# Hybrid decoder block on eight cores: order of VectorE work and of half projection groups in differential attention, a third retention buffer

### Which function is being tuned?

```python
x = x + 0.5 * swiglu_ffn(rms_norm(x, g_ffn1), w_ffn1_in, w_ffn1_out)
h = rms_norm(x, g_mix)
rq, rk, rv, rg, dq, dk, dv, mq, gates = split(h @ w_in)
...
# retention: 4 heads, 16 chunks of 128 rows, value width 512
ret = rms_norm(retention(rq, rk, rv, positions)) * silu(rg)
# differential attention: 8 heads, two maps of 64, causal
dqn, dkn = rms_norm(dq, g_diff_q), rms_norm(dk, g_diff_k)
p = softmax(causal(dqn @ dkn.T / 8))          # per head and map
dif = (p[:, :, 0] - lam * p[:, :, 1]) @ dv
dif = rms_norm(dif, g_diff_out) * (1 - lam_init)
...
y = gt0 * (ret @ w_br_ret) + gt1 * (dif @ w_br_diff) + gt2 * (mo @ w_br_mem)
x = x + y @ w_o
x = x + 0.5 * swiglu_ffn(rms_norm(x, g_ffn2), w_ffn2_in, w_ffn2_out)
```

### What does the change do?

VectorE's order in an attention block becomes: copies of projections, normalisation of older query/key groups (before a copy only where both use the same buffer), pieces of finished tiles, copies of finished queries. The pieces of a tile are spread over the three blocks after the one that finished it, two mixes with the ratio, two mixes with the sum, four scalings. TensorE makes the half groups between the two value products of a block. Three instead of two query/key pairs of head 0 are projected in the prelude, in another order. Retention has three result buffers. Two sums of the mixer's norm (third and fourth sequence quarter), until now in the first retention step, move: one to the end of the first SwiGLU, one later in the step.

```diff
@@ -146,15 +146,15 @@
 def att_pre():
 
     dv = [("dv", 0, c, 0) for c in range(16)]
-    qk = [[("qk", 0, t, w) for w in (1, 0)] for t in range(2)]
-    return dv[:10] + qk[0] + dv[10:12] + qk[1] + dv[12:]
+    qk = [[("qk", 0, t, w) for w in (1, 0)] for t in range(3)]
+    return dv[:8] + qk[0] + dv[8:10] + qk[1] + dv[10:12] + qk[2] + dv[12:]
 
 
 def att_groups(h):
 
     qk = [[("qk", h + 1, t, 1), ("qk", h + 1, t, 0)] for t in range(NT)] if h < 7 else []
     if h == 0:
-        return [("qk", 0, t, w) for t in (2, 3) for w in (1, 0)] + sum(qk, [])
+        return [("qk", 0, 3, w) for w in (1, 0)] + sum(qk, [])
     if h < 4:
         lo, hi = ((0, 5), (5, 10), (10, 16))[h - 1]
         dv = [("dv", 1, c, 0) for c in range(lo, hi)]
@@ -176,7 +176,7 @@
         n, given = len(todo), 0
         for j in range(18):
             b = h * 18 + j
-            goal = min(n, 2 * j + 2) if h == 0 and j < 4 else min(n, -(-n * (j + 1) // 18))
+            goal = min(n, 2 * j + 2) if h == 0 and j < 2 else min(n, -(-n * (j + 1) // 18))
             while todo and given < goal and len(fill[b]) < 2:
                 u, i = todo[0]
                 if i == 0:
@@ -410,7 +410,7 @@
         sgR = L.many("sgR", 2, 4 * TT, BF16)
         Tm = L.many("Tm", 5, TT, F32)
         stbf = L.many("stbf", 4, TT, BF16)
-        rets = L.many("rets", 2, TT, BF16)
+        rets = L.many("rets", 3, TT, BF16)
         junk = L.one("junk", TT, BF16)
         sD = L.many("sD", 2, TT, BF16)
         keep = L.one("keep_sb", 192, F32)
@@ -776,6 +776,8 @@
                 if tag == "f1" and b == 5:
                     if 8 * t + c + 2 in MIX_ONES:
                         dve_mix_sum(MIX_ONES[8 * t + c + 2])
+                    if 8 * t + c == 28:
+                        dve_mix_sum(2)
                     if 14 <= 8 * t + c < 22:
                         dve_h("mix", 0, 8 * t + c - 14)
                 continue
@@ -968,7 +970,7 @@
         for u in range(NU):
             for i in range(12):
                 pe_ret_proj(u, i)
-                if u == 0 and i in (1, 6):
+                if u == 0 and i in (1, 8):
                     pe_ones("mix", 2 if i == 1 else 3, 0)
                 if u and i == 0:
                     pe_ret_scores(u - 1)
@@ -1059,9 +1061,10 @@
 
     def dve_ret_chunk(u, c):
         col, p = (u * 4 + c) % 8, u % 2
-        if u or c >= 2:
-            dve.wait_ge(*sp_flip.at("RT", *((u, c - 2) if c >= 2 else (u - 1, c + 2))))
-        dve.scalar_tensor_tensor(out=rets[c % 2][:, :], in0=bk(3 + c % 2), scalar=ssq[:, col:col + 1],
+        n = u * 4 + c
+        if n >= 3:
+            dve.wait_ge(*sp_flip.at("RT", *divmod(n - 3, 4)))
+        dve.scalar_tensor_tensor(out=rets[n % 3][:, :], in0=bk(3 + c % 2), scalar=ssq[:, col:col + 1],
                                  in1=sgR[p][:, c * TT:(c + 1) * TT], op0=ALU.mult, op1=ALU.mult)._wait_ge(
             *r_ss.at(u, c, 2)).then_inc(*r_ts.up(u, c))
 
@@ -1070,8 +1073,8 @@
         for u in range(NU):
             for i in range(12):
                 dve_ret_proj(u, i)
-                if u == 0 and i in (0, 4):
-                    dve_mix_sum(2 if i == 0 else 3)
+                if u == 0 and i == 6:
+                    dve_mix_sum(3)
                 if u < 3 and 2 <= i < 10:
                     dve_h("mix", u + 1, i - 2)
                 if u and i == 0:
@@ -1098,7 +1101,7 @@
         h, t = divmod(u, 4)
         o = (t * 16 + h * 4 + c) * TT
         sp.wait_ge(*r_ts.at(u, c))
-        flip(RT[:, o:o + TT].rearrange("p (e q) -> p e q", e=4), rets[c % 2][:, :], "RT", u, c)
+        flip(RT[:, o:o + TT].rearrange("p (e q) -> p e q", e=4), rets[(u * 4 + c) % 3][:, :], "RT", u, c)
 
     def sp_ret():
         for u in range(NU):
@@ -1532,7 +1535,7 @@
 
     PRE, (FILL, FEND) = att_pre(), att_fill()
 
-    ENDED = {b: [u for u in FEND if FEND[u] == b] for b in range(-3, NBLK + 4)}
+    ENDED = {b: [u for u in FEND if FEND[u] == b] for b in range(-4, NBLK + 4)}
     FORDER = PRE + list(FEND)
     FBANK = {u: 4 + n % 4 for n, u in enumerate(PRE)}
     FBANK.update((u, 6 + n % 2) for n, u in enumerate(FEND))
@@ -1655,10 +1658,12 @@
         for b in range(NBLK + 1):
             if b < NBLK:
                 pe_att_scores(b)
-            for n in (2 * b - 2, 2 * b - 1) if b else ():
-                pe_att_pv(n)
+            if b:
+                pe_att_pv(2 * b - 2)
             for u, half in FILL[b] if b < NBLK else ():
                 pe_att_proj(u, half)
+            if b:
+                pe_att_pv(2 * b - 1)
             for u in ENDED[b - 1]:
                 if u[0] == "qk":
                     pe_att_norm(u)
@@ -1706,10 +1711,10 @@
             for u in ENDED[b - 1]:
                 if u[0] == "qk":
                     act_att_ln(u)
-            for h, t in TAIL_ACT.get(b, ()):
+            for h, t in DONE[b - 2]:
                 act_att_tail(h, t)
-        for b in sorted(x for x in TAIL_ACT if x > NBLK):
-            for h, t in TAIL_ACT[b]:
+        for b in range(NBLK + 1, NBLK + 3):
+            for h, t in DONE[b - 2]:
                 act_att_tail(h, t)
 
     def dve_att_copy(u):
@@ -1746,9 +1751,6 @@
             dve.wait_ge(*d_dn.at(*TILES[x - 2], 3))
         dve.tensor_copy(out=r4[:, (qt % 2) * 2 + q, :], in_=bk(4 + q)[:, 0:258])._wait_ge(
             *d_pv.at(h, qt, q)).then_inc(*d_u.up(h, qt, q))
-
-
-    PIECES = ("ratio",) + tuple(f"mix{i}" for i in range(4)) + ("sum",) + tuple(f"out{i}" for i in range(4))
 
     def dve_att_piece(h, t, what):
         x = TILES.index((h, t))
@@ -1782,29 +1784,23 @@
                                      in1=gdo[:, :], op0=ALU.mult, op1=ALU.mult)._wait_ge(
                 *d_ta.at(h, t, 1)).then_inc(*d_dn.up(h, t, i))
 
-    def att_tails():
-
...
-    TAILS = att_tails()
-    TAIL_ACT = {b: [(h, t) for h, t, w in got if w == "sum"] for b, got in TAILS.items()}
-    TAIL_ACT = {b: x for b, x in TAIL_ACT.items() if x}
+
+    DONE = {b: [] for b in range(-3, NBLK + 4)}
+    for n, (h, qt, p) in enumerate(PAIRS):
+        if p == qt and qt % 2 == 1:
+            DONE[n // 2 + 1].append((h, qt // 2))
+
+    def dve_att_tail(b):
+
+        for h, t in DONE[b - 3]:
+            for i in range(4):
+                dve_att_piece(h, t, f"out{i}")
+        for h, t in DONE[b - 2]:
+            for what in ("mix2", "mix3", "sum"):
+                dve_att_piece(h, t, what)
+        for h, t in DONE[b - 1]:
+            for what in ("ratio", "mix0", "mix1"):
+                dve_att_piece(h, t, what)
 
     def dve_att():
         for g in range(2):
@@ -1814,21 +1810,21 @@
             if j >= 3 and PRE[j - 3][0] == "qk":
                 dve_att_normed(PRE[j - 3])
         for b in range(NBLK + 1):
-            for u in ENDED[b - 3]:
-                if u[0] == "qk":
-                    dve_att_normed(u)
+            made = [u for u in ENDED[b - 3] if u[0] == "qk"]
             for u in ENDED[b - 1]:
+                if made and u[0] == "qk" and QK.index(u) == QK.index(made[0]) + 2:
+                    dve_att_normed(made.pop(0))
                 dve_att_copy(u)
+            for u in made:
+                dve_att_normed(u)
+            dve_att_tail(b)
             for n in (2 * b - 2, 2 * b - 1) if b else ():
                 h, qt, p = PAIRS[n]
                 if p == qt:
                     for q in range(2):
                         dve_att_out(h, qt, q)
-            for piece in TAILS[b]:
-                dve_att_piece(*piece)
-        for b in range(NBLK + 1, len(TAILS)):
-            for piece in TAILS[b]:
-                dve_att_piece(*piece)
+        for b in range(NBLK + 1, NBLK + 4):
+            dve_att_tail(b)
 
     def pool_att_square(u):
         i = QK.index(u)
```

### What does the profiler show before the change?

The page is one execution under the profiler, slowest core; times in us unless marked ns, Lnnn a source line. Parts: engine busy times, 40 slices in busy tenths (PEclk is TensorE's granted clock), DMA queues, the critical chain, the costliest instruction groups (busy, mean ns, idle before and its releaser), DMA issues.

```text
span 2422.8 us, 36768 instructions; the slowest of 8 cores (2414.9 to 2422.8 us)
## 1 busy us (share of the span) xinstructions
PE 2335.2 (96%) x13314; PEld 1122.7 (46%) x13314; DVE 1210.5 (50%) x2360; ACT 1014.3 (42%) x1695; POOL 138.7 (6%) x165
## 2 busy tenths in 40 slices
PE   8999999999999999999999999988889999999999
PEld 3444444444444444444444555554454444444444
DVE  5655555566555552113444666666554574443344
ACT  4201111456677775226611777777761231111100
POOL 0000000310000000000000211111100000000000
PEclk9999999999999999999999999999999999999999
DMA  8313231354241533232122100210024412211213
GB/s 219 63 24 55 40 53 18 109 115 72 43 83 32 86 57 70 44 66 49 35 36 35 26 10 12 43 28 10 10 47 104 105 27 53 42 29 35 52 27 131
DMA packets 86506, 132.85 MB, mean 55 GB/s; under 512 B 71616, under 2 KB 72000, under 8 KB 74816
## 3 DMA queue, kind: packets, MB, share of 16 engines
q0 software_dynamic: 10512, 75.50, 18.0%
q1 hardware_dynamic: 75824, 55.00, 8.7%
HBM read 172.43 MB, written 16.78 MB: 78 GB/s over the span
## 4 chain that ended last, share of the span: by engine, by line
PE 85%; DVE 5%; ACT 4%; issue 3%; DMA 2%; POOL 1%; SPq 0%; DVEq 0%; POOLq 0%; ACTq 0%
PE pw L671 25%; PE pw L649 12%; PE pw L1184 9%; PE pw L923 9%; PE pw L1161 6%; PE pw L921 4%; PE pw L1637 3%; PE pw L1395 2%; PE pw L1878 2%; PE pw L1572 2%; ACT ET L1696 2%; PE pw L1568 2%; PE pw L1604 2%; DMA RT<-rets 1%; DVE dU L1747 1%
## 5 line engine op out<-in xcount | busy, mean ns | idle before, releaser
L671 PE MATMUL pw<-hT,wbuf 128*128 128x512 bf16 x2816 | 655.8, 380 | 3.7 <-DVE hT L575 3.2
L671 PEld LDWEIGHTS pw<-hT,wbuf 128*128 128x128 bf16 x2816 | 275.7, 98 | 337.9 <-issue 7.7
L689 ACT ACTIVATE sgf<-pw 128x512 f32<-128x512 f32 x176 | 104.9, 597 | 736.8 <-PE pw L671 736.7
L649 PE MATMUL pw<-uu,wbuf 128*128 128x512 bf16 x1408 | 348.9, 379 | 0.0
L923 PE MATMUL pw<-wbuf,hT 128*128 128x512 bf16 x1024 | 235.4, 384 | 8.7 <-DVE Tm L1040 4.6
L1696 ACT ACTIVATE ET<-pw 128x1024 bf16<-128x1024 f32 x224 | 219.8, 1019 | 30.3 <-PE pw L1604 29.2
L751 DVE TENSOR_TENSOR uu<-pw,sgf 128x512 bf16<-128x512 f32 x176 | 121.5, 691 | 221.6 <-PE pw L671 221.5
L649 PEld LDWEIGHTS pw<-uu,wbuf 128*128 128x128 bf16 x1408 | 137.7, 98 | 165.9 <-issue 0.8
L1637 PE MATMUL pw<-Vd,ET 128*128 128x129 bf16 x2176 | 159.2, 221 | 24.1 <-DVE dU L1747 22.2
L774 DVE SCALAR_TENSOR_TENSOR xT<-pw,xT 128x512 f32<-128x512 f32 x192 | 130.4, 689 | 100.6 <-PE pw L649 97.6
L1161 PE MATMUL pw<-hT,wbuf 128*128 128x512 bf16 x704 | 166.3, 379 | 0.0
(11 more groups left out here) (169 smaller groups left out, 2684.8 us busy)
## 6 DMA issues: line engine op xcount, KB each, us to landing
wbuf<-w_in POOLq DMA_DIRECT2D x26, 1024.0 KB, 11.1
wbuf<-w_ffn_in POOLq DMA_DIRECT2D x21, 1024.0 KB, 9.8
wbuf<-w_ffn_out POOLq DMA_DIRECT2D x10, 1024.0 KB, 9.2
xT<-x SPq DMA_DIRECT2D x8, 1024.0 KB, 14.0
xs<-xT SPq DMA_DIRECT2D x4, 2048.0 KB, 8.0
wbuf<-w_br_ret POOLq DMA_DIRECT2D x4, 1024.0 KB, 10.2
wbuf<-w_mem_kv POOLq DMA_DIRECT2D x4, 1024.0 KB, 9.5
x2l<-xs SPq DMA_DIRECT2D x2, 2048.0 KB, 16.3
```

The costliest lines, as they stand in the source:

```text
L649: mm = pe.matmul(bk(bank), lhsT=wt[:, r * 1024 + c * 128:r * 1024 + (c + 1) * 128], rhs=uu[uu_slot(*u)][:, :], start=r == 0, stop=r == len ...
L671: mm = pe.matmul(bk(bank_), lhsT=wt[:, o:o + 128], rhs=hs(t, k), start=k == 0, stop=k == KC - 1)
```

### How long did it take before?

| | before |
|---|---|
| median of 3 runs | 2423.16 us (2422.99 to 2423.48) |
| profiled execution | 2423.88 us, span 2422.8 us on the slowest core |
| spans of the 8 cores | 2414.9 to 2422.8 us |
| TensorE busy | 2335.2 us (96%) |
| VectorE busy | 1210.5 us (50%) |
| ScalarE busy | 1014.3 us (42%) |
| GpSimd busy | 138.7 us (6%) |
| granted TensorE clock, all cores | 0.993 to 0.996 of full speed |
| first and last value product of the attention blocks | 1342.8 and 1803.6 us |

### What was predicted before the run?

The prediction took TensorE to bound the kernel, in the attention blocks too, so its idle time counts. Terms -13 - 10 - 4 + 9 = -18 us gave 2405 us, range 2393 to 2418 us.

### Faster or slower?

Change in run time: -0.7%.

The changed kernel takes 2404.97 us; the ratio to the kernel before is 0.993, 95% interval 0.9906 to 0.9954. Three of its five runs had one die at a lowered clock and are left out; the other two took 2404.97 us, the run in which the profile was taken, and 2406.65 us. The spans of the cores are 2398.2 to 2403.9 us, the granted clock 0.995 to 0.998.

The account below looks back on a forecast made before the run.

Parts of the forecast that it names:

- -13 us for copies of finished queries: Attention blocks: half groups moved into the gap remove 13 us of TensorE's 22.2 us wait for VectorE's copies, in 32 places.
- -10 us for squares: Attention blocks: projection copy first and half group ending earlier take 10 us off TensorE's 17.2 us wait for GpSimd's squares.
- -4 us at the start of retention: Start of retention: the moved norm sums save 4 us of TensorE's single 4.6 us wait; the third buffer saves nothing.
- +9 us given back: Attention blocks: 9 us lost to more waiting for exponentials and half groups starting before ScalarE may have read their bank.
- the allowance for the tile pieces: Attention blocks: up to four pieces, 1.54 us in one block, precede VectorE's copy, so the whole wait won't go.
- the slower case that the forecast named: Attention blocks: pieces delay 32 copies by 49 us, half groups cover 33, 16 us left; about 2434 us; slower 0.07.

### Why the sum was right and its terms were not

The forecast was 2405 us, the measured time 2404.97 us. The sum was -13 us for copies of finished queries, -10 us for squares, -4 us at the start of retention, +9 us given back. None of these terms held its size, and two had the wrong sign; that they cancelled was luck. What the two profiles of slowest cores show is +7.3 us for copies of finished queries, -16.2 us for squares, -5.6 us in retention, -2.0 us for exponentials on which TensorE waits, and -2.4 us in the end of the first SwiGLU (-0.3) and in time between waits that no row names (-2.1): -18.9 us.

**The main cause of the gain is that VectorE copies a projection before it normalises an older one.** With this one step undone and everything else as changed, the kernel took 2423.0 us, ratio 0.9999 to the kernel before: all 18 us are gone. In the kernel before, the copy that GpSimd's square needs stood behind a normalisation that waits for ScalarE; VectorE stood still for 74.2 us at those normalisations, in the change for 16.8 us, and with the step undone for 77.0 us. TensorE's wait for squares went 17.2, 1.0, 11.2 us. The 18 us that came back when the step was undone are not squares alone: all named waits together grew by 9.5 us, and the granted clock of 0.992 instead of 0.995 makes some 7 us more, an estimate from these two figures over the span. The Trainium skill, "TensorE: Matmul & The Clock Gate", section "Architectural detail: the array is 16× 32×32, not 1× 128×128", says that VectorE's queue is strictly first in, first out. These rows agree: a finished projection waits behind an instruction whose input isn't ready.

**The second half of the cause is the half group in the gap; neither works alone.** With the half groups behind both value products again and VectorE as changed, the wait for copies of finished queries was 50.9 us instead of 29.5 and the kernel took 2444.1 us. With VectorE's order as before and the half groups in the gap the wait for squares was 29.3 us and the kernel took 2426.1 us. Both together take 2405 us. A reader who had tried either alone would have dropped it.

**The squares (-10 us) were right in kind and too small.** The argument was that the copy comes first and the half group ends earlier; the wait fell by 16.2 us. The second reason isn't needed: with the half groups back at the old place the wait stayed at 1.0 us. By itself it didn't help either, as the 29.3 us with VectorE's order as before show.

**The copies of finished queries (-13 us) were wrong: the wait grew by 7.3 us.** The step that failed is the allowance for the tile pieces that the new order puts in front of the copies. The forecast saw them and charged them only against part of the gain. In one block of the change, for instance, they take 1.92 us, and TensorE waits 1.75 us behind the half group. Where the diagonal pair is the first of its block the wait is now 24.3 us in 21 places instead of 22.2 us in 32. Where it is the second, the forecast held that the scores of the next block still cover the copy; there 11 waits are new, 5.1 us in all. With the copies put in front of the pieces the wait falls from 29.5 to 11.2 us and the kernel takes 2394.5 us. The half groups thus do cover most of these copies, but in the change the pieces use that up. This was the mechanism of the slower case that the forecast named, with 16 us left uncovered in the 32 places; the wait grew by 2.1 us there and by 5.1 us where that case saw none.

**The start of retention (-4 us) was wrong.** TensorE's single wait of 4.6 us was put down to two sums of the mixer's norm in the first retention step, which the change moves, without looking where it lay. It lies at 611 us, in the fifth of 16 steps, and comes from VectorE waiting 7.00 us, up to 608.92 us, for a transposing DMA. Two 1 MB weight loads had been issued at 591 and 593 us. The transpose, issued between them at 592.2 us, landed after 16.6 us; on a core without the wait it was issued ahead of both and landed after 5.7 us. That the loads delayed it is inferred from this. The third retention buffer, which the forecast said would save nothing, is what meets it. With two buffers alone put back the wait returned on one core of eight and the kernel took 2404.4 to 2408.3 us; in the kernel before three cores had it. So it is worth between nothing and some 3 us of the slowest core's time, depending on where it strikes, and the 5.6 us by which retention got shorter in the two profiles of slowest cores overstates it. The moved sums are worth nothing in the kernel's time: with them alone put back it took 2405.0 us. They removed a 4.1 us wait for ScalarE, but GpSimd then issued its next weight load 6.2 us earlier (495.80 instead of 502.00 us), and TensorE waited 2.7 to 6.1 us for the load already under way. In the profile before that load had landed at 501.8 us, only 1.1 us before the wait for ScalarE ended, so little was to be had there at all; in the change it landed 18.8 instead of 16.6 us after its issue. That the two loads slow each other is inferred from the times, not measured by itself.

**The +9 us given back did not come.** No wait of TensorE for ScalarE to read the bank of a half group shows in the change, and the waits for exponentials fell from 12.9 to 10.9 us.

In the attention blocks of the slowest core, then: waits for copies of finished queries, squares and exponentials together 52.3 to 41.4 us, that is -10.9; 16 matmuls fewer, -3.9 (given back in the prelude); and 2.1 us that no row names. The measured -16.9 us is their sum.

### What carries over to other kernels?

On an engine that works in order, put the instruction that another engine's chain waits for ahead of one that itself waits, and look for the case in the idle time before a group, not in its busy time (here 74.2 us of idle VectorE, while VectorE was busy only 50% of the span). When work is moved into a gap, check what else the releasing engine now does before it releases; here 1.9 us of pieces undid the cover, and their place alone was worth 10 us. Before a single long wait is charged to a part of a change, find its place in the timeline and on the other cores.

### What did the hardware show that was not expected?

**GpSimd's square got slower where it meets VectorE's normalisation.** The median is 1040 ns in the kernel before and 1039 ns with the normalisation first, but 1406 ns in the change, where the normalisation follows the copy. The 1406 ns stand for two kinds of squares: 29 of the 64 overlap no normalisation and last 1.03 to 1.04 us; 33 start while one is running and last 1.40 to 1.56 us each (in one block the normalisation runs from 1595.49 to 1596.23 us and the square from 1595.72 to 1597.13 us). Each of these 33 lasts longer by the overlap less 0.14 us. In the two other places the square keeps its 1.04 us, and the normalisation lasts 1.06 and 1.59 instead of 0.75 us. The Trainium skill, "SBUF — State Buffer", section "SBUF: two separate sides", says that a VectorE operation with two SBUF inputs and a GpSimd operation that reads SBUF lock each other out of a shared port pair. The trace agrees: the normalisation reads the copy and the reciprocal root from SBUF, and where both meet one of the two lasts longer, by 0.37 us in the block above. GpSimd's busy time rose from 138.7 to 150.9 us, and it cost nothing, as the wait for squares is 1.0 us.

**A wait costs more than its length, through the clock.** After some waits TensorE went on at the lower of its two levels, 1.2 instead of 2.4 GHz, for a while: the 24 matmuls behind the 4.56 us wait took 7.76 instead of 5.34 us, and a half group behind a 2.83 us wait took 1.91 instead of 1.03 us; the granted clock in the 2 us behind either wait was 0.50 of full speed. In the run with the half groups behind both value products the clock fell eleven times in the attention blocks, each time in or just behind a wait of 1.7 to 3.0 us, and in the change twice; not every such wait was followed by a fall. With the half groups behind, 21.4 us more waiting for finished queries went with 39 us more time, of which the clock makes some 17 us, an estimate from the granted 0.988 over 2442 us against 0.995 over 2404 us. The Trainium skill, "TensorE: Matmul & The Clock Gate", section "What's actually happening", says that the engine runs at half its clock by default and activity releases the full one; these rows agree in kind.
